# Scores of two units issued in a row in the attention stages of a two-layer streaming encoder step

## What was changed

In the loop on PE, where a unit of even number and its follower both use score banks chosen by parity (every unit of layer 0; streams and query tiles 0 to 2 of layer 1), the scores of both are issued in the step of the even one, and the odd one's step issues none. The waits inside `scores` are unchanged: each unit's scores wait for the reductions of the unit two before it. The loops of DVE, ACT and POOL are unchanged.

```diff
+        def in_twos(layer, i):
+
+            return i + 1 < NU and all(layer == 0 or (UNITS[k]["t"] or 0) < 3 for k in (i, i + 1))
...
                 for n in range(NU + LAG):
                     if n == 2:
                         lead()
-                    if n < NU:
+                    if n < NU and not (n % 2 and in_twos(layer, n - 1)):
                         scores(n)
+                        if n % 2 == 0 and in_twos(layer, n):
+                            scores(n + 1)
                     gs = AT[layer][n]
```

## The computation

```python
# layer 0, per query tile: 256 keys of the window and 16 meta keys, 16 heads of 64 channels
s_band = einsum('bnqcgd,bnscd->bncgqs', qb, kb) * scale + b_band
s_band = where(valid, s_band, -inf)
s_meta = einsum('bnqcgd,bmcd->bncgqm', qb, km) * scale + b_meta
p = sink_softmax(concatenate([s_meta, s_band], -1), sinks)
o = einsum('bncgqm,bmcd->bnqcgd', p[..., :16], vm) + einsum('bncgqs,bnscd->bnqcgd', p[..., 16:], vb)
# layer 1: s + bias, masked to the keys that a search has chosen, softmax, times the values
```

## The kernel as it stood

| | before |
|---|---|
| median of three runs | 3005.79 us |
| the profiled execution's own time | 3008.66 us |
| its span | 3006.8 us |
| PE busy | 2885.0 us (96%) |
| DVE busy | 1523.5 us (51%) |
| ACT busy | 678.3 us (23%) |
| POOL busy | 895.4 us (30%) |
| units of layer 0 attention | about 178 to 390 us |
| query tiles 0 to 2 of layer 1 | about 1665 to 1750 us |

### Its profile

One profiled execution on the slowest core, in us unless ns is written; L12 is line 12 of the kernel. 1 busy time (PEld: TensorE's weight loads), 2 busy tenths in 40 slices (PEclk: granted clock), 3 DMA queues, 4 the chain that ended last, 5 costly groups with the idle time before them and its releaser, 6 DMA issues. The chain is left out here.

```text
span 3006.8 us, 47718 instructions
## 1 busy us (share of the span) xinstructions
PE 2885.0 (96%) x18405; PEld 2710.9 (90%) x18405; DVE 1523.5 (51%) x2727; ACT 678.3 (23%) x1324; POOL 895.4 (30%) x860
## 2 busy tenths in 40 slices
PE   8999999999999999998779899999999999999997
PEld 6977798999999999986579677789899999999996
DVE  5146615444444444445478877531644444444445
ACT  3035511000000000013366655531100000000002
POOL 4233333222222222223023754323222222222221
PEclk8999999999999999999989899999999999999998
DMA  4430011111111111113012000011111111111111
GB/s 121 72 88 10 21 29 36 43 35 38 39 42 42 42 42 42 42 35 122 6 33 56 28 13 9 20 72 43 36 43 41 36 42 42 42 42 39 38 35 73
DMA packets 178196, 129.66 MB, mean 43 GB/s; under 512 B 25313, under 2 KB 168353, under 8 KB 177846
## 3 DMA queue, kind: packets, MB, share of 16 engines
q1 hardware_dynamic: 178066, 127.90, 14.9%
HBM read 111.13 MB, written 15.16 MB: 42 GB/s over the span
## 5 line engine op out<-in xcount | busy, mean ns | idle before, releaser
L660 DVE TENSOR_TENSOR h<-h,ps_gemm 128x1170 f32<-128x1170 f32 x192 | 263.7, 1374 | 407.6 <-PE ps_gemm L1403 232.2
L1172 POOL CAST w_hi<-w_raw 128x1024 fp32r<-128x1024 f32 x120 | 124.8, 1040 | 1130.9 <-PE ps_gemm L1387 625.6
L1387 PE MATMUL ps_gemm<-xh,w_hi 128*128 128x390 f32 x1920 | 448.1, 341 | 0.0
L1387 PE MATMUL ps_gemm<-xh,w_lo 128*128 128x390 f32 x1920 | 448.1, 342 | 0.0
L1387 PE MATMUL ps_gemm<-xl,w_hi 128*128 128x390 f32 x1920 | 446.1, 340 | 0.0
L1387 PEld LDWEIGHTS ps_gemm<-xh,w_hi 128*128 128x128 f32 x1920 | 352.5, 189 | 0.0
L1387 PEld LDWEIGHTS ps_gemm<-xl,w_hi 128*128 128x128 f32 x1920 | 349.4, 189 | 0.0
L1387 PEld LDWEIGHTS ps_gemm<-xh,w_lo 128*128 128x128 f32 x1920 | 349.1, 189 | 0.0
L1175 POOL TENSOR_TENSOR w_lo<-w_raw,w_hi 128x1024 fp32r<-128x1024 f32 x120 | 287.4, 2395 | 17.4
L1353 PE MATMUL ps_gemm<-xl,w_hi 128*128 128x390 f32 (+1 forms) x1152 | 271.9, 345 | 0.0
L1403 PE MATMUL ps_gemm<-gu_lo,w_hi 128*128 128x390 f32 x1056 | 248.7, 344 | 0.0
(11 more groups left out here) (380 smaller groups left out, 4353.4 us busy)
## 6 DMA issues: line engine op xcount, KB each, us to landing
w_raw<-in_w_gate SPq DMA_DIRECT2D x44, 512.0 KB, 3.9
w_raw<-in_w_up SPq DMA_DIRECT2D x44, 512.0 KB, 3.9
w_raw<-in_w_down SPq DMA_DIRECT2D x44, 512.0 KB, 3.4
w_raw<-in_w_in_b SPq DMA_DIRECT2D x13, 512.0 KB, 4.0
w_raw<-in_w_qkv_a SPq DMA_DIRECT2D x10, 512.0 KB, 4.0
residual_park<-h SPq DMA_DIRECT2D x1, 4680.0 KB, 13.7
h<-residual_park SPq DMA_DIRECT2D x8, 585.0 KB, 8.6
out<-yt SPq DMA_DIRECT2D x9, 512.0 KB
```

The costliest lines, as they stand in the source:

```text
L660: dve.tensor_tensor(c3(h[:, m, :]), c3(h[:, m, :]), pse(j), ALU.add).then_inc(evac[j % 2], 1)
L1172: pool.tensor_copy(whi[c % 3][:], raw[c % 2][:]).then_inc(w_hi_done, 1)
L1387: mm = pe.matmul(ps[j % 2][:, m_, 0:CH], w[:, k, :], x[:, k, m_ * CH:(m_ + 1) * CH], start=(k == 0 and w is wh and x is XH), stop=(k == KT ...
```

## A guess before measuring

The prediction took PE to bound layer 0's attention; 49 twos at 0.25 us of wait (12.3 us) less 0.11 us of seam (5.4 us) gave +7 us, about 3013 us, range 2998 to 3025 us.

## Timing with the edit

New time over old: 1.0059, so slower.

The change took 3023.64 us, the median of four runs (3020.28 to 3025.36), against 3005.78 us before (four runs, 3004.72 to 3006.38): the ratio is 1.0059, with a 95% interval of 1.0045 to 1.0073. The profiled execution of the change took 3020.28 us, its span 3018.5 us; that of the kernel before has a span of 3006.8 us, so the two traces lie 11.7 us apart. The change's profiled execution is the shortest of its four, and the only one at a mean granted clock of 0.982; the others had 0.978 to 0.979.

The account below looks back on a forecast made before the run.

Parts of the forecast that it names:

- That PE bounds layer 0: Layer 0's attention, 240 to 300 us: PE busy for all 60 us, DVE for 37.56 us; only PE's seams and new waits count.
- The saving of the seam: On PE, one switch fewer per two between full-array products and half-array scores: 0.11 us each, 5.4 us over 49 twos.
- the upside: Wait near 0.05 us, scores overlapping on both array halves save 0.2 us per two: 2998 us; faster by over 0.2%: chance 0.22.
- The wait: PE's second scores of a two wait for DVE's reduction of the unit just before: 0.25 us per two, 12.3 us over 49.
- one of the two named: DVE's reduction follows `finish`, held by PE's last products before the two, or by the inverse of row sums behind ACT's exponential.
- the sum: Over 36 + 13 twos, waits of 12.3 us less seams of 5.4 us: net +7 us, slower by a little.
- somewhat more: In layer 1's first tiles, where DVE also makes masks, PE's wait could exceed 0.25 us per two; no size given.

## Looking back

### Why the time rose, and where the prediction was right or wrong

The main cause is a new wait on PE, and its source is program order on DVE. The second scores of a two need the score bank of the unit just before the two, a step sooner than single scores do. DVE frees this bank with a reduction that stands behind copies, the inverse of the row sums and `finish`. With late reductions, twos in layer 0 alone took 3013.59 us, against 3005.29 us for the kernel before; with the reductions (and five memsets) moved out of the way they took 3002.17 us, and PE's 7.9 us of waits on reductions in this stage went to none. The moves alone, without twos, took 3004.94 us. Twos in layer 1 alone took 3014.37 us. In the change's trace PE's waits on DVE's results in layer 1's attention rose from 1.9 to 8.0 us, and this attention took 6.3 us more.

- That PE bounds layer 0 and that only its seams and waits count: right. Over 28 units at full clock PE took 79.1 us before, 80.4 us with the twos and 76.6 us with the twos and early reductions.
- The saving of the seam, put at 0.11 us per two: the sign was right, the size too small. Without waits 14 twos saved 79.2 - 76.6 = 2.6 us, or 0.19 us each. The two scores also overlap: the second begins 0.65 us after the first, where single scores hold PE for 0.77 us. This was the upside that the prediction named at 0.2 us per two; that it comes from the two halves of the array, as it said there, no run shows.
- The wait, put at 0.25 us per two: right on average in the middle of layer 0. Late instead of early reductions cost 80.5 - 76.6 = 3.9 us over 14 twos, 0.28 us each; it is uneven, as in six of the 14 PE stood 0.30 to 0.66 us without a weight load. The chain was one of the two named, the inverse behind ACT's exponential and not the last products before the two: in the trace the inverse waits for ACT, then copy, `finish` and reduction follow without a gap, and PE starts 0.06 us after the maximum is out. The Trainium skill, "PSUM — Partial Sum Buffer", section "Engine vs sequencer instructions", says that VectorE's queue is strict first in, first out. The trace agrees: the reductions of unit 5 start only when the five memsets ahead of them are through.
- The step that failed is the sum: one price for all 49 twos, 0.25 - 0.11 = 0.14 us net, with layer 1 only "somewhat more". By the medians it was 8.3 / 36 = 0.23 us in layer 0 and 9.1 / 13 = 0.70 us in layer 1, with the twos in one layer alone. What was missed is what else DVE has in its order. In layer 0 five memsets of the window mask held one two for 2.4 us, more than a quarter of what that layer lost. In layer 1 mask operations of up to 1.5 us stand between one step's reductions and the next, and the reductions also wait for the masked bias that POOL makes (0.55 us in the longest of PE's waits, 1.3 us); PE's waits on near reductions there rose from 0.3 to 4.8 us. The 0.14 us stands close to what the middle of layer 0 shows (+0.09 us), in part by luck, as both terms came out larger than estimated. The time came out at +17.9 us in place of +7, inside the range by 1.4 us.
- The clock plays a smaller part. Runs of the kernel before had mean granted clocks of 0.980 to 0.984, most often 0.983; three of four runs of the change had 0.978 to 0.979 and took 2.7 to 5.1 us more than the one at 0.982. So a few of the 17.9 us go with it. Why the clock was lower in them stays open: only the run at 0.982 has a trace. In that trace layer 0's attention grew by 6.1 us, and by estimate 0.03 x 62 = 1.9 us of it go with a mean clock of 0.89 in 178 to 240 us, where it was 0.92 before.
- In layer 1 the cause is less closely shown: in the change's trace the new waits (6.1 us) are of the size of the loss (6.3 us), but no run takes them away. With both reductions moved to the head of DVE's step and the mask operations in pairs the twos cost nothing (3013.67 against 3014.24 us), but that order alone lost 8.7 us, and in its trace the moved reductions wait for POOL (13.9 us in nine waits, 1.0 us in the change). How much of layer 1's loss belongs to the mask operations and how much to POOL stays open.

### What to carry to other kernels

Issuing a producer's work one step early also asks for its buffer one step early: before doing so, find the instruction that frees the buffer, and read off all that stands ahead of it in that engine's program order, rare operations such as memsets and masks too. If the freeing operation can stand first in its step, the early issue can pay; here that turned +8.3 us in layer 0 into -3.1 us against the kernel before, though a step of 3 us lies within the noise of the whole time (at the same clock near 200 us, layer 0's attention itself was 5.4 us shorter). Before moving it, look at what else it reads: in layer 1 it waited at its new place for another engine's result and held up all that stood behind it. And don't price all places by the middle of the steady stage: price the first units and the stage where the other engine is busiest by rows of their own.

### What the runs showed of the hardware

Scores of two units in a row, each of two half-array matmuls and two short ones, take 1.41 us, where two singles, at 0.77 us each, take 1.54 us. The other saving lies where the odd step's products run straight into transposes: with early reductions the products' last loads run from 310.58 to 310.88 us and those of the transposes begin at 310.80 us, where single scores begin 0.11 us after the products' loads.

The clock's half-speed stretches near 200 us differ from run to run. The three kernels that change layer 1 alone have the same program in layer 0 as the kernel before; in 178 to 240 us their mean clocks were 0.97, 0.97 and 0.92, and their layer 0 attention took 197.0, 197.1 and 200.0 us, against 200.0 us at 0.92 before. In 178 to 240 us (busy time of PE, PEld, DVE, ACT and POOL, granted clock, DMA share, GB/s) the kernel before, the change and the kernel with DVE's moves in layer 0 alone had mean clocks of 0.92, 0.89 and 0.86, the last without any twos:

```profile
178.00:240.00 62.00, 59.51 (x552) 46.63 (x551) 34.91 (x151) 32.91 (x110) 17.68 (x64) 0.92 0.23 70
```

```profile
178.00:240.00 62.00, 55.88 (x503) 44.10 (x503) 30.95 (x140) 30.25 (x102) 16.08 (x59) 0.89 0.25 73
```

```profile
178.00:240.00 62.00, 59.31 (x511) 46.07 (x513) 32.67 (x144) 31.01 (x106) 16.86 (x62) 0.86 0.24 72
```

So a difference of a few us that shows only in this stretch is no finding on the change; the stretch of 28 units at full clock repeated within 0.1 us between kernels that should agree there (79.1 and 79.2 us without twos, 80.4 and 80.5 us with them).
